# Two SiLU gates from tanh instead of exp, in the tile stage of a hybrid decoder layer on one NeuronCore

## The chip, the cores and the metric

The kernel runs on 1 core of one Trainium2 chip. The metric is the device time of one execution in microseconds (us). The shown times are three runs of the kernel before; the profile is one more execution of it, taken by the hardware profiler.

## What is computed

One layer of a hybrid decoder. 16 meta rows and 1024 prompt rows go through it as one sequence, and 8 sample rows each attend to their own paged cache of 4096 positions. One input projection feeds a Mamba-2 head group and a latent-attention head group; an output projection and a SwiGLU FFN follow. Cut to what the change touches:

```python
def causal_conv(xpad, w, b):
    L = xpad.shape[1] - (CONV_W - 1)
    out = b
    for k in range(CONV_W):
        out = out + xpad[:, k:k + L] * w[k]
    return out
...
    xa = jax.nn.silu(causal_conv(xpad, conv_w, conv_b))
...
    dt = jax.nn.softplus(dt_raw.astype(jnp.float32) + dt_bias.astype(jnp.float32))
...
    y = y.reshape(b, t, SSD_WIDTH) * jax.nn.silu(z.astype(jnp.float32))
```

SiLU is x times the sigmoid of x. It stands twice: behind the convolution (768 columns a row) and on z (512 columns a row). In the same part, dt goes through a softplus, whose last step in the kernel is a logarithm.

## The kernel before, in words

Five blocks run one after the other: the tile stage (about 0 to 448 us of the profiled execution), the prompt's attention (455 to 624), the samples' attention (627 to 1158), the mixing and output projection (1159 to 1290) and the FFN (1290 to the end). In each block every engine has its own program, written out by hand in the order in which it is to run, and semaphores tie the engines together. Nothing reorders it.

The tile stage takes nine tiles: tile 0 with the 16 meta rows and the 8 samples (24 rows), and tiles 1 to 8 with 128 rows each. Tiles 1 to 6 run in a hardware loop of three passes with two tiles a pass; 0, 7 and 8 are written out. For each tile PE makes the projections of the *next* tile (L777, `t_w_in` and `t_xT`) between the turns (L784, transposes against an identity matrix) and the scan's products of the present one. The rest, for tile t:

- ACT (`iteration`): absolute value and exponential for dt (L530, L531), two squares with sums for the latents' norms (L532, L533), the exponential of -z (`t_zex`, L535), the logarithm for dt (L537), then copies out of PSUM by one helper (L455): `t_raw` and `t_z` of the next tile, `t_clT`, `t_xs`, `t_bn`, and later the exponential of minus the convolution of the next tile (`t_ex`, L500), `t_q`, `t_v`, `t_xT` of the tile after that, `t_kT`.
- DVE: the convolution's taps (L650, L652) for the next tile; at the head of a tile the small steps of dt (L666 to L670), then the conv gate: 1 added (L611), reciprocal (L612), product (L674); the scaled latents `t_cq` and `t_lat` (L677, L678), `t_xdt` (L689), the decay differences `t_seg` (L697), then the z gate: L611, L612 on `t_zex` and the product L705; then `norm_x` (L617) of the tile after the next, which waits for POOL's `t_stx` (L353).
- POOL: `t_cz` (L400), the rotary embedding (L386 to L391), `t_ud` (L408), which PE needs for the running sums (L777 `t_ud` and `t_ones`), the masked `t_seg` (L420), and reciprocal square roots (L353).

In the samples' attention, PE makes keys from the cached latents in one long stream: 8 samples, each of 8 groups of pages. For each group PE turns the cached latents, ACT copies them (`s_b_latT_hi`, L1799), PE makes the keys' products in three matmuls for each part (L2062), ACT squares each of the four results out of PSUM (`s_b_ksq`, L1814), DVE sums the squares (L1969). PE can fill a PSUM bank again only when its square is done. Once a sample, ACT's program has the function `rstd` in this stream: it makes the keys' reciprocal norms by a logarithm and an exponential (L1554, L1556):

```python
        self.out(act.activation(self.rs[:, :, :], self.ssq[p][:, :, :], ACT.Ln), "ln_done")
        act.wait_ge(self.S["ln_done"], b + 1)
        self.out(act.activation(self.rs[:, :, :], self.rs[:, :, :], ACT.Exp, scale=-0.5), "rs_ready")
```

An instruction named ACT_TABLE_LOAD stands in ACT's program where the functions that follow need another set of tables than the one in the engine. It is put in when the program is built: the kernel names only the first set, `natural_log_exp_and_others`, at L452.

Of the kernel before, what the change touches and what calls it, by code (L numbers as in the profile page):

```python
# [25 lines left out]
ALU = mybir.AluOpType  # L26
ACT = mybir.ActivationFunctionType
# [13 lines left out]
ODD = META + NS  # L41
# [3 lines left out]
CT = CONV // P  # L45
# [15 lines left out]
CW0 = 3 * 8  # L61
N_TAPS = CW0 + 5
N_ODD_STORES = 7
POOL_TWO, ACT_TWO, DVE_TWO = 16, 2, 24


class Steps:
# [39 lines left out]
def tiles_block(nc, a, s, regions, loads):  # L107
# [10 lines left out]
    ps = ctx.enter_context(nc.psum_tensor("t_ps", [P, 8, 512], F32))  # L118
# [27 lines left out]
    z = [sb(f"z{i}", [P, SW]) for i in range(2)]  # L146
# [11 lines left out]
    conv = sb("conv", [P, CT, P])  # L158
    ex = sb("ex", [P, CT, P])
    zex = sb("zex", [P, SW])  # L160
# [21 lines left out]
    sT = sb("sT", [P, CT, N_TAPS])  # L182
# [8 lines left out]
    up_weights = sem("up_weights")  # L191
    names = """consts a_exp folded up_folded x_squared x_rstd x_normed xT_ready0 xT_ready1 xT_copied0 xT_copied1
    xbc_ready0 xbc_ready1 xbc_copied0 xbc_copied1 z_ready z_copied dq_ready dq_copied kv_ready kv_copied
    halo_done conv_done conv_exp conv_silu z_exp z_silu dt_in dt_exp dt_w dt_ln dt_done ud_ready
    cl_squared cl_rstd cl_normed clT_ready0 clT_ready1 clT_copied0 clT_copied1
    xs_ready bT_ready xs_copied bn_copied acs_ready acs_copied bc_ready bc_taken cb_ready cb_taken
    seg_done seg_exp last_exp decay_in decay_exp cz_ready att_ready xdt_ready xw_ready dx_ready
# [5 lines left out]
    S = {n: sem(n) for n in names}  # L203
# [5 lines left out]
    dve_steps = Steps(sem("dve_steps"), "dve")  # L209
    pool_steps = Steps(sem("pool_steps"), "pool")  # L210

    def out(ins, name):
        ins.then_inc(S[name], 1)
# [236 lines left out]
    def _(act):  # L450
# [3 lines left out]
        def copy(dst, src, name):  # L454
            out(act.activation(dst, src, ACT.Copy), name)  # L455
# [21 lines left out]
        def copy_xbc(t, p):  # L477
            R = rows(t)

            after(act, "halo_done", t)  # L480
            act.wait_ge(S["xbc_ready0"], t + 1)
            copy(raw[p][:, 0:4, 3:3 + R], ps[:, 2, 0:4 * R].rearrange("p (k r) -> p k r", r=R), "xbc_copied0")
            act.wait_ge(S["xbc_ready1"], t + 1)
            copy(raw[p][:, 4:6, 3:3 + R], ps[:, 3, 0:2 * R].rearrange("p (k r) -> p k r", r=R), "xbc_copied1")
            act.wait_ge(S["z_ready"], t + 1)

            after(act, "y_done", t - 1)
            copy(z[p][0:R, :], ps[0:R, 0, :], "z_copied")

        def copy_rest(t, p):  # L490
            R = rows(t)
# [2 lines left out]
            act.wait_ge(S["kv_ready"], t + 1)  # L494
            copy(kv[p][0:R, :], ps[0:R, 2, 0:N_KV], "kv_copied")

        def exp_conv(t):
            R = rows(t)
            act.wait_ge(S["conv_done"], t + 1)
            out(act.activation(ex[:, :, 0:R], conv[:, :, 0:R], ACT.Exp, scale=-1.0), "conv_exp")  # L500

        square_x(0, 0, 0)
        square_x(1, 0, 1)
# [6 lines left out]
        act.activation(rawn[:, 0:4 * P], ps[0:ODD, 4, :], ACT.Copy)  # L510
        copy(rawn[:, 4 * P:], ps[32:32 + ODD, 5, 0:2 * P], "rawn_copied")
        act.wait_ge(S["z_ready"], 1)
        copy(z[0][0:ODD, :], ps[64:64 + ODD, 0, :], "z_copied")
        act.wait_ge(S["dq_ready"], 1)
        copy(dq[0][0:ODD, :], ps[96:96 + ODD, 1, 0:N_DQ], "dq_copied")
        act.wait_ge(S["kv_ready"], 1)
        copy(kv[0][0:ODD, :], ps[32:32 + ODD, 4, 0:N_KV], "kv_copied")
        act.wait_ge(S["sconv_ready"], 1)
        copy(sT[:, :, :], ps[:, 3, 0:CT * N_TAPS].rearrange("p (c r) -> p c r", c=CT), "sconv_copied")
        act.wait_ge(S["xbc_ready0"], 1)  # L520
        copy(raw[0][:, 0:4, 3:3 + ODD], ps[:, 6, 0:4 * ODD].rearrange("p (k r) -> p k r", r=ODD), "xbc_copied0")
        act.wait_ge(S["xbc_ready1"], 1)
# [2 lines left out]
        def iteration(t, c, p, ahead, after_it):  # L525
            R = rows(t)
            C = META if R == ODD else P

            act.wait_ge(S["dt_in"], t + 1)
            act_steps(act, act.activation(dts[0:R, AV, :], dts[0:R, V, :], ACT.Abs))  # L530
            out(act.activation(dts[0:R, U, :], dts[0:R, AV, :], ACT.Exp, scale=-1.0), "dt_exp")  # L531
            act.activation(junk_cl[0:R, 0:QL], dq[p][0:R, SH:N_DQ], ACT.Square, scale=QL ** -0.5, accum_out=stc[0:R, 0:1])  # L532
            out(act.activation(junk_cl[0:R, QL:QL + KL], kv[p][0:R, 0:KL], ACT.Square, scale=KL ** -0.5,  # L533
                               accum_out=stc[0:R, 1:2]), "cl_squared")
            out(act.activation(zex[0:R, :], z[p][0:R, :], ACT.Exp, scale=-1.0), "z_exp")  # L535
            act.wait_ge(S["dt_w"], t + 1)
            out(act.activation(dts[0:R, LN, :], dts[0:R, W, :], ACT.Ln), "dt_ln")  # L537
            if after_it:
                copy_xbc(t + 1, 1 - p)
            act.wait_ge(S["clT_ready0"], t + 1)  # L540
            copy(clT[:, 0:4, 0:R], ps[:, 4, 0:4 * R].rearrange("p (k r) -> p k r", r=R), "clT_copied0")
            act.wait_ge(S["xs_ready"], t + 1)
            copy(xs[0:R, :], ps[0:R, 6, :], "xs_copied")
            act.wait_ge(S["bT_ready"], t + 1)
            copy(clT[:, 4, 0:R], ps[:, 5, 0:R], "clT_copied1")

            nb = 2 if R == ODD else 1
            copy(bn[0:R, 0:nb * P], ps[0:R, 5, P:(1 + nb) * P], "bn_copied")
            act.wait_ge(S["acs_ready"], t + 1)
            act.activation(dts[0:C, EACS, :], ps[0:C, 7, 0:SH], ACT.Exp)  # L550
            copy(dts[0:C, ACS, :], ps[0:C, 7, 0:SH], "acs_copied")
            act.wait_ge(S["bc_ready"], t + 1)
            last = ps[:, 6:8, 0:4 * C].rearrange("p b (h i) -> p b h i", i=C)[:, :, :, C - 1]
            out(act.activation(dts[:, DLAST, :].rearrange("p (b h) -> p b h", b=2), last, ACT.Exp), "last_exp")
            act.wait_ge(S["decay_in"], t + 1)
            out(act.activation(dts[0:C, DEC, :], dts[0:C, DIN, :], ACT.Exp), "decay_exp")
            act.wait_ge(S["seg_done"], t + 1)
            out(act.activation(seg[0:C, :, 0:C], seg[0:C, :, 0:C], ACT.Exp), "seg_exp")
            if ahead:
                square_x(t + 2, c + 1, p)  # L560
            if after_it:
                copy_rest(t + 1, 1 - p)
                exp_conv(t + 1)
            act.wait_ge(S["q_ready"], t + 1)
            copy(q[0:R, :, :].rearrange("p (b h) d -> p b (h d)", b=2), ps[0:R, 4:6, 0:4 * QK], "q_copied")
            act.wait_ge(S["kvu_ready"], t + 1)
            up = ps[0:R, 6:8, :].rearrange("p b (h d) -> p b h d", d=NOPE + VD)
            out(act.activation(ksq[0:R, :, :].rearrange("p (b h) d -> p b h d", b=2), up[:, :, :, 0:NOPE],
                               ACT.Square, scale=QK ** -0.5), "kn_squared")
            free(act, "v", t)  # L570
            copy(v[0:R, :].rearrange("p (b h d) -> p b h d", b=2, d=VD), up[:, :, :, NOPE:NOPE + VD], "v_copied")
            act.wait_ge(S["kr_done"], t + 1)
            out(act.activation(junk_kr[0:R, :], kr[0:R, :], ACT.Square, scale=QK ** -0.5,
                               accum_out=stq[0:R, 4 * H:4 * H + 1]), "kr_squared")
            act.wait_ge(S["q_roped"], t + 1)
            out(act.activation(qsq[0:R, :, :], q[0:R, :, :], ACT.Square, scale=QK ** -0.5), "q_squared")
            if ahead:
                copy_xT(t + 2)
            act.wait_ge(S["y_done"], t + 1)
            for g in range(SG):  # L580
                w = SW // SG
                ins = act.activation(junk_y[0:C, g * w:(g + 1) * w], y[0:C, g * w:(g + 1) * w], ACT.Square,
                                     scale=w ** -0.5, accum_out=sty[0:C, g:g + 1])
            out(ins, "y_squared")
            free(act, "kT", t)
            for j, b in ((0, 5), (1, 4)):
                act.wait_ge(S[f"kT_ready{j}"], t + 1)
                copy(kT[:, 4 * j:4 * j + 4, 0:R], ps[0:QK, b, 0:4 * R].rearrange("p (h r) -> p h r", r=R), f"kT_copied{j}")

        exp_conv(0)  # L590
        iteration(0, 0, 0, True, True)
        act.wait_ge(stored["odd"], 16 * N_ODD_STORES)
        with act.Fori(0, 3) as i:
# [12 lines left out]

    @block.vector
    def _(dve):
        def add_one_reciprocal(ap):

            dve_steps(dve, dve.tensor_scalar(ap, ap, 1.0, None, ALU.add))  # L611
            dve_steps(dve, dve.reciprocal(ap, ap))  # L612

        def norm_x(t, p):
            R = rows(t)
# [45 lines left out]
        def iteration(t, p, ahead, after_it):  # L661
            R = rows(t)
# [6 lines left out]

            out(dve.scalar_tensor_tensor(out=dts[0:R, W1, :], in0=dts[0:R, W, :], scalar=-1.0, in1=dts[0:R, U, :],  # L670
                                         op0=ALU.add, op1=ALU.subtract), "dt_w")
            dve.wait_ge(S["conv_exp"], t + 1)
            add_one_reciprocal(ex[:, :, 0:R])
            out(dve.tensor_tensor(out=conv[:, :, 0:R], in0=conv[:, :, 0:R], in1=ex[:, :, 0:R], op=ALU.mult), "conv_silu")  # L674
            dve.wait_ge(S["cl_rstd"], t + 1)
            free(dve, "lat", t)
            dve.tensor_scalar(cq[0:R, :], dq[p][0:R, SH:N_DQ], stc[0:R, 2:3], None, ALU.mult)  # L677
# [1 line left out]
                                         op0=ALU.mult, op1=ALU.mult), "cl_normed")  # L679
# [7 lines left out]
                                         op0=ALU.mult, op1=ALU.mult), "dt_done")  # L687
# [8 lines left out]
            for h in range(SH):  # L696
# [3 lines left out]
            dve.wait_ge(S["cb_ready"], t + 1)  # L700
            out(dve.tensor_tensor(out=cbm[0:C, :, 0:C], in0=ps[0:C, 5, 2 * P:2 * P + 2 * C].rearrange("p (g i) -> p g i", g=SG),
                                  in1=bc(upper[0:C, 0:C], SG, 1), op=ALU.mult), "cb_taken")
            dve.wait_ge(S["z_exp"], t + 1)
            add_one_reciprocal(zex[0:R, :])
            out(dve.tensor_tensor(out=z[p][0:R, :], in0=z[p][0:R, :], in1=zex[0:R, :], op=ALU.mult), "z_silu")  # L705
            if ahead:
                norm_x(t + 2, p)
            if after_it:
# [2087 lines left out]
```

## Time and profile before

| what | value |
|---|---|
| runs, us | 2068.72, 2067.61, 2065.2 (median 2067.61) |
| profiled execution: span from the first to the last instruction | 2057.1 us |
| median of the runs above that span | 10.5 us |
| mean granted TensorE clock | 0.985 |
| PE busy | 1963.1 us (95% of the span) |
| DVE, ACT, POOL busy | 1199.2 us, 625.1 us, 636.7 us |

The page gives no device time for the profiled execution apart from its span, so the 10.5 us is what lies around the span by the runs. PE is busy for nearly all of it; what another engine does shows in the time only where PE waits for it, so a reader looks first for the waits of PE in each stage, and then for what the named engine did just before.

### The profile page before, as it was taken

What the parts mean: (1) busy time and instruction counts of PE and PEld (TensorE: products, weight loads), DVE (VectorE), ACT (ScalarE), POOL (GpSimd) and SP (SyncE); (2) the same over time, 40 slices, a digit from 0 to 9 for tenths busy, and PEclk for the clock granted to TensorE, in tenths of its full rate; (3) what the DMA queues carried; (4) which work ended last, traced back from release to release, by engine and by line L of the source; (5) the groups of instructions that cost most, each with busy time, mean ns of one, the idle gap of its engine ahead of it and who ended that gap; (6) DMA issues with size and microseconds to landing.
All of it is one profiled execution on the core that took longest, in us unless ns stands there. A gap on an engine that the chain in (4) does not pass through costs nothing. (4 is left out here: it accounts for less than half of the span.)

```text
span 2057.1 us, 35140 instructions
## 1 busy us (share of the span) xinstructions
PE 1963.1 (95%) x13151; PEld 1589.9 (77%) x13151; DVE 1199.2 (58%) x2028; ACT 625.1 (30%) x1313; POOL 636.7 (31%) x582
## 2 busy tenths in 40 slices
PE   7999999769999999999999899999999999999998
PEld 4666666546667777777777687889988998899887
DVE  5676666746765856666667655545444544444444
ACT  2323332315444445444444421211111111111110
POOL 2333444330005533333324432422322232223211
PEclk9999999979999999999999999999999999999999
DMA  6111111165411114332223210221022102210202
GB/s 230 22 40 39 44 39 39 47 152 133 102 51 37 22 47 146 96 92 66 64 64 88 104 42 22 82 62 42 21 61 61 41 20 61 61 40 21 61 20 83
DMA packets 181134, 132.05 MB, mean 64 GB/s; under 512 B 61821, under 2 KB 166062, under 8 KB 180886
## 3 DMA queue, kind: packets, MB, share of 16 engines
q1 hardware_dynamic: 179830, 129.38, 22.1%
q0 software_dynamic: 144, 1.08, 0.3%
q8 instruction: 73, 1.20, 0.2%
q14 instruction: 47, 0.39, 0.1%
q10 hardware_dynamic: 1040, 0.00, 0.0%
HBM read 110.81 MB, written 19.65 MB: 63 GB/s over the span
## 5 line engine op out<-in xcount | busy, mean ns | idle before, releaser
L2684 PE MATMUL sm_ps<-nT_hi,f_gu_hi 128*128 128x344 f32 x1056 | 337.6, 320 | 2.8 <-DVE f_e L2643 2.5
L2684 PE MATMUL sm_ps<-nT_hi,f_gu_lo 128*128 128x344 f32 x1056 | 337.0, 319 | 0.0
L2684 PE MATMUL sm_ps<-nT_lo,f_gu_hi 128*128 128x344 f32 x1056 | 336.9, 319 | 0.0
L1870 POOL TENSOR_TENSOR s_b_latT<-s_b_latT_hi,s_b_latT_lo 128x1024 f32<-128x1024 f32 x64 | 154.0, 2406 | 324.1 <-DVE s_b_latT_lo L1942 324.1
L1969 DVE TENSOR_REDUCE s_b_ssq<-s_b_ksq 128x8 f32<-128x512 f32 x256 | 172.4, 684 | 114.4 <-ACT s_b_ksq L1814 112.4
L1814 ACT ACTIVATE s_b_ksq<-sm_ps 128x512 f32<-128x512 f32 x256 | 153.1, 598 | 204.5 <-PE sm_ps L2062 167.3
L2062 PE MATMUL sm_ps<-s_b_wk_hi,s_b_latT_hi 128*128 128x512 f32 x512 | 207.0, 404 | 5.3 <-ACT s_b_ksq L1814 5.2
L2684 PEld LDWEIGHTS sm_ps<-nT_hi,f_gu_hi 128*128 128x128 f32 x1056 | 198.5, 188 | 4.1 <-DVE f_e L2643 2.8
L2062 PE MATMUL sm_ps<-s_b_wk_hi,s_b_latT_lo 128*128 128x512 f32 x512 | 200.9, 392 | 0.0
L2062 PE MATMUL sm_ps<-s_b_wk_lo,s_b_latT_hi 128*128 128x512 f32 x512 | 200.1, 391 | 0.0
L2684 PEld LDWEIGHTS sm_ps<-nT_lo,f_gu_hi 128*128 128x128 f32 x1056 | 198.1, 188 | 0.4
L2684 PEld LDWEIGHTS sm_ps<-nT_hi,f_gu_lo 128*128 128x128 f32 x1056 | 198.4, 188 | 0.0
L2628 DVE TENSOR_TENSOR h<-sm_ps,h 128x1024 f32<-128x1024 f32 x88 | 107.8, 1224 | 144.5 <-PE sm_ps L2713 144.5
L2639 DVE TENSOR_SCALAR f_e<-f_e 128x344 f32<-128x344 f32 x66 | 28.1, 426 | 226.0 <-ACT f_e L2592 226.0
L2640 DVE RECIPROCAL f_e<-f_e 128x344 f32<-128x344 f32 x66 | 152.0, 2303 | 2.2
L2548 POOL TENSOR_TENSOR f_hid_lo<-f_e,f_hid_hi 128x344 fp32r<-128x344 f32 x66 | 61.5, 932 | 280.0 <-ACT f_hid_hi L2600 280.0
L2713 PE MATMUL sm_ps<-f_wd_hi,f_hid_hi 128*128 128x512 f32 x352 | 140.2, 398 | 0.2 <-issue 0.2
L2713 PE MATMUL sm_ps<-f_wd_lo,f_hid_hi 128*128 128x512 f32 x352 | 138.7, 394 | 0.0
L2713 PE MATMUL sm_ps<-f_wd_hi,f_hid_lo 128*128 128x512 f32 x352 | 138.6, 394 | 0.0
L2137 POOL TENSOR_TENSOR f_gu_lo<-gu_raw,f_gu_hi 128x1024 fp32r<-128x1024 f32 x44 | 106.5, 2441 | 87.1 <-ACT f_gu_hi L2133 86.7
L777 PE MATMUL t_ps<-t_w_in,t_xT 128*128 128x512 f32 (+2 forms) x384 | 130.8, 497 | 0.0
L2062 PEld LDWEIGHTS sm_ps<-s_b_wk_hi,s_b_latT_hi 128*128 128x128 f32 x512 | 96.6, 189 | 27.6 <-issue 6.6
(377 smaller groups left out, 3534.1 us busy)
## 6 DMA issues: line engine op xcount, KB each, us to landing
p_latn<-in_cache_kv_latent SPq DMA_DIRECT2D x256, 128.0 KB, 2.0
gu_raw<-in_w_gate SPq DMA_DIRECT2D x22, 512.0 KB, 4.1
gu_raw<-in_w_up SPq DMA_DIRECT2D x22, 512.0 KB, 5.3
f_wd_raw<-in_w_down SPq DMA_DIRECT2D x11, 1024.0 KB, 5.1
t_w_in<-in_w_in SPq DMA_DIRECT2D x8, 980.0 KB, 10.6
t_x<-in_x_prompt SPq DMA_DIRECT2D x8, 512.0 KB, 4.4
p_krn<-in_cache_k_rope SPq DMA_DIRECT2D x256, 16.0 KB, 1.8
w_raw<-in_w_out SPq DMA_DIRECT2D x8, 512.0 KB, 7.0
```

The costliest lines, as they stand in the source:

```text
L777: ins = pe.matmul(dst, l, r, start=(n == 0), stop=(n == len(lhsT) - 1))
L1814: out(act.activation(ksq[j % 2][:, :], ps[:, 3 + j % 2, :], ACT.Square, scale=QK ** -0.5), "sq_done")
L1870: out(pool.tensor_tensor(out=flat(latT), in0=flat(latT_hi).bitcast(F32), in1=flat(latT_lo).bitcast(F32), op=ALU.add), "sum_done")
L1969: out(dve.tensor_reduce(ssq[p][:, GP * g + j, :], by_head(ksq[j % 2][:, :], NOPE), AXX, ALU.add), "red_done")
L2062: ins = pe.matmul(ps[:, 3 + j % 2, :], l[g % 2][:, c, j, :], w[:, c, :], start=(c == 0 and l is latT_hi and w is wk_hi), stop=(c == 1 and ...
L2137: pool.tensor_tensor(out=self.lo[p][:, j, :, :], in0=self.raw[:, j, :, :], in1=self.hi[p][:, j, :, :].bitcast(F32), op=ALU.subtract).then_ ...
L2548: out(pool.tensor_tensor(out=hid_lo[q][:, fi, cols], in0=e[c][:, :], in1=hid_hi[q][:, fi, cols].bitcast(F32), op=ALU.subtract), "hid_lo_done")
L2628: out(dve.tensor_tensor(out=rows_, in0=ps[0:R, bank:bank + 2, :], in1=rows_, op=ALU.add), "h_added")
L2639: dve_steps(dve, dve.tensor_scalar(e[c][:, :], e[c][:, :], 1.0, None, ALU.add))
L2640: dve_steps(dve, dve.reciprocal(e[c][:, :], e[c][:, :]))
L2684: ins = pe.matmul(ps[:, bank + j, 0:W], w[fi][:, j, k, :], x[:, k, cols], start=(k == 0 and w is gu_hi and x is nT_hi), stop=(k == KD - 1 ...
L2713: ins = pe.matmul(ps[0:R, bank + c, :], x[q][:, fi, col:col + R], w[:, fi, cols], start=(fi == 0 and w is wd_hi and x is hid_hi), stop=(fi ...
```

## The change

Both gates are written as x/2 (1 + tanh(x/2)). The halves are made where a copy or a weight is made anyway: z is copied out of PSUM with a scale of 0.5, and the convolution's weights and bias are halved in the copy of `t_sT` in the prologue, which becomes two copies, since other columns of it stay as they are. ACT then makes the tanh of what lies there, and DVE has one operation, (tanh + 1) times x/2, in place of an addition, a reciprocal and a product. In ACT's order of a tile the tanh of z now stands behind the logarithm. `DVE_TWO` is the number of DVE's counted steps in two tiles, smaller now that two of three steps of each gate are gone.

```diff
-POOL_TWO, ACT_TWO, DVE_TWO = 16, 2, 24
+POOL_TWO, ACT_TWO, DVE_TWO = 16, 2, 16
...
             after(act, "y_done", t - 1)
-            copy(z[p][0:R, :], ps[0:R, 0, :], "z_copied")
+            out(act.activation(z[p][0:R, :], ps[0:R, 0, :], ACT.Copy, scale=0.5), "z_copied")
...
-        def exp_conv(t):
+        def tanh_conv(t):
             R = rows(t)
             act.wait_ge(S["conv_done"], t + 1)
-            out(act.activation(ex[:, :, 0:R], conv[:, :, 0:R], ACT.Exp, scale=-1.0), "conv_exp")
+            out(act.activation(ex[:, :, 0:R], conv[:, :, 0:R], ACT.Tanh), "conv_tanh")
...
-        copy(sT[:, :, :], ps[:, 3, 0:CT * N_TAPS].rearrange("p (c r) -> p c r", c=CT), "sconv_copied")
+        turned_taps = ps[:, 3, 0:CT * N_TAPS].rearrange("p (c r) -> p c r", c=CT)
+        act.activation(sT[:, :, 0:CW0], turned_taps[:, :, 0:CW0], ACT.Copy)
+        out(act.activation(sT[:, :, CW0:N_TAPS], turned_taps[:, :, CW0:N_TAPS], ACT.Copy, scale=0.5), "sconv_copied")
...
-            out(act.activation(zex[0:R, :], z[p][0:R, :], ACT.Exp, scale=-1.0), "z_exp")
             act.wait_ge(S["dt_w"], t + 1)
             out(act.activation(dts[0:R, LN, :], dts[0:R, W, :], ACT.Ln), "dt_ln")
+            out(act.activation(zex[0:R, :], z[p][0:R, :], ACT.Tanh), "z_tanh")
...
-        def add_one_reciprocal(ap):
-
-            dve_steps(dve, dve.tensor_scalar(ap, ap, 1.0, None, ALU.add))
-            dve_steps(dve, dve.reciprocal(ap, ap))
+        def gate(dst, tanh):
+
+            return dve.scalar_tensor_tensor(out=dst, in0=tanh, scalar=1.0, in1=dst, op0=ALU.add, op1=ALU.mult)
...
-            dve.wait_ge(S["conv_exp"], t + 1)
-            add_one_reciprocal(ex[:, :, 0:R])
-            out(dve.tensor_tensor(out=conv[:, :, 0:R], in0=conv[:, :, 0:R], in1=ex[:, :, 0:R], op=ALU.mult), "conv_silu")
+            dve.wait_ge(S["conv_tanh"], t + 1)
+            out(gate(conv[:, :, 0:R], ex[:, :, 0:R]), "conv_silu")
...
-            dve.wait_ge(S["z_exp"], t + 1)
-            add_one_reciprocal(zex[0:R, :])
-            out(dve.tensor_tensor(out=z[p][0:R, :], in0=z[p][0:R, :], in1=zex[0:R, :], op=ALU.mult), "z_silu")
+            dve.wait_ge(S["z_tanh"], t + 1)
+            out(gate(z[p][0:R, :], zex[0:R, :]), "z_silu")
```

The programs as built differ in more than that. ACT in the tile stage, from the dt exponential of a tile to the copy of the next tile's z (`t_zex` is the gate's buffer for z, `t_dts` holds dt's small steps), before:

```order
L531 ACTIVATE t_dts<-t_dts 128x8
L532 ACTIVATE t_junk_cl,t_stc<-t_dq 128x384
L533 ACTIVATE t_junk_cl,t_stc<-t_kv 128x256
L535 ACTIVATE t_zex<-t_z 128x512
L537 ACTIVATE t_dts<-t_dts 128x8
L481 REGISTER_ALU
L455 ACTIVATE t_raw<-t_ps 128x4x128
```

and in the changed program:

```order
L533 ACTIVATE t_dts<-t_dts 128x8
L534 ACTIVATE t_junk_cl,t_stc<-t_dq 128x384
L535 ACTIVATE t_junk_cl,t_stc<-t_kv 128x256
L538 ACT_TABLE_LOAD
L538 ACTIVATE t_dts<-t_dts 128x8
L539 ACT_TABLE_LOAD
L539 ACTIVATE t_zex<-t_z 128x512
L481 REGISTER_ALU
L455 ACTIVATE t_raw<-t_ps 128x4x128
```

The logarithm and the z function have changed places, and a table load stands ahead of each of the two. The same pair stands in all nine tiles, 18 loads, and one more ahead of the first tanh of the convolution (L500). Then ACT in the samples' attention, around `rstd`, whose source lines are not edited (in the changed program their numbers are one lower), before:

```order
L1814 ACTIVATE s_b_ksq<-sm_ps 128x512 x4
L1818 ACTIVATE s_b_scs_2608<-sm_ps 128x128
L1554 ACTIVATE s_b_rs<-s_b_ssq_2602 128x256
L1556 ACTIVATE s_b_rs<-s_b_rs 128x256
L1799 ACTIVATE s_b_latT_hi<-sm_ps 128x2x256 x2
```

and in the changed program:

```order
L1813 ACTIVATE s_b_ksq<-sm_ps 128x512 x4
L1817 ACTIVATE s_b_scs_2553<-sm_ps 128x128
L1553 ACT_TABLE_LOAD
L1553 ACTIVATE s_b_rs<-s_b_ssq_2547 128x256
L1555 ACT_TABLE_LOAD
L1555 ACTIVATE s_b_rs<-s_b_rs 128x256
L1798 ACTIVATE s_b_latT_hi<-sm_ps 128x2x256 x2
```

Here too a load stands ahead of each of the two functions, once for each of the eight samples: 16 loads. With the one at L452 the changed program executes 36 table loads, where the one before executes 1. None stands in the prompt's attention or in the FFN. DVE at the z gate (`t_cbm` is the masked C-B product), before:

```order
L701 TENSOR_TENSOR t_cbm<-t_ps,t_upper 128x256
L611 TENSOR_SCALAR t_zex<-t_zex 128x512
L92 REGISTER_ALU
L612 RECIPROCAL t_zex<-t_zex 128x512
L92 REGISTER_ALU
L705 TENSOR_TENSOR t_z<-t_z,t_zex 128x512
L616 REGISTER_ALU
L617 TENSOR_SCALAR t_x<-t_x,t_stx 128x1024
```

and in the changed program:

```order
L701 TENSOR_TENSOR t_cbm<-t_ps,t_upper 128x256
L613 SCALAR_TENSOR_TENSOR t_z<-t_zex,t_z 128x512
L617 REGISTER_ALU
L618 TENSOR_SCALAR t_x<-t_x,t_stx 128x1024
```

Two operations of DVE are gone here, and two more in the same way at the conv gate. The orders of PE, POOL and SP are the same in both programs.

## Rows read from the trace of the kernel before

**Rows 1.** The page's header: the span.

```profile
span 2057.1 us, 35140 instructions
```

**Rows 2.** PE's waits, 45 to 400 us: engine waited for; total us, times, longest.

```profile
PE t_ps L777 <- POOL t_ud L408: 9.4, 6, 1.7
...
PE t_ps L777 <- ACT t_xT L455: 3.7, 6, 0.6
```

**Rows 3.** Windows: us; PE, PEld, DVE, ACT, POOL busy; PE clock, DMA share, GB/s.

```profile
189.00:236.00 47.00, 44.19 (x229) 31.43 (x228) 32.11 (x67) 14.89 (x39) 19.15 (x30) 1.00 0.14 42
640.00:1160.00 520.00, 512.62 (x4195) 404.35 (x4193) 339.50 (x630) 251.59 (x491) 190.66 (x85) 1.00 0.26 69
```

**Rows 4.** DVE groups, 45 to 449 us: count, busy us, mean ns, idle before.

```profile
L612 DVE RECIPROCAL t_ex<-t_ex 128x768 f32<-128x768 f32 x8 | 39.6, 4953 | 0.3
L612 DVE RECIPROCAL t_zex<-t_zex 128x512 f32<-128x512 f32 x8 | 26.8, 3353 | 0.3
```

**Rows 5.** The only table load: duration min/median/max in ns, start.

```profile
L452 ACT ACT_TABLE_LOAD  x1: 1283/1283/1283, 0.8 to 0.8; - x1
```

**Rows 6.** Timeline of a steady tile: start us, us, engine, instruction, [idle before, releaser].

```profile
231.99 0.60 ACT L455 ACTIVATE t_z<-t_ps 128x512 f32<-128x512 f32 x1 [6.38 <-PE t_ps L777]
...
233.60 0.69 DVE L689 TENSOR_TENSOR t_xdt<-t_ps,t_dts 128x512 f32<-128x512 f32 x1 [1.64 <-ACT t_xs L455]
...
234.83 1.98 PE L777 MATMUL t_ps<-t_ud,t_ones 128*128 128x512 f32 x4 [1.66 <-POOL t_ud L408]
```

**Rows 7.** Timeline behind the z gate of that tile, POOL and DVE.

```profile
243.19 0.56 POOL L353 TENSOR_TENSOR t_stx<-t_stx,t_mhalf 128x1 f32<-128x1 f32 x1
...
243.99 0.75 DVE L617 TENSOR_SCALAR t_x<-t_x,t_stx 128x1024 f32<-128x1024 f32 x1
```

**Rows 8.** Timeline at the head of tile 8, POOL and PE.

```profile
409.01 0.70 POOL L353 TENSOR_TENSOR t_stc<-t_stc,t_mhalf 128x2 f32<-128x2 f32 x1
...
415.86 0.90 PE L784 MATMUL t_ps<-t_ident,t_cq 128*128 128x128 f32 x3 [9.07 <-DVE t_lat L678]
```

**Rows 9.** Timeline at the head of tile 0, ACT and PE.

```profile
46.23 0.60 ACT L455 ACTIVATE t_z<-t_ps 128x512 f32<-128x512 f32 x1 [0.46 <-PE t_ps L777]
...
48.91 0.62 PE L777 MATMUL t_ps<-t_ud,t_ones 16*128 16x64 f32 x4 [0.97 <-DVE t_xdt L689]
```

**Rows 10.** Samples: PE's waits (640 to 1160 us); timeline of ACT and PE.

```profile
PE sm_ps L2062 <- ACT s_b_ksq L1814: 5.2, 7, 1.1
...
838.16 0.42 ACT L1554 ACTIVATE s_b_rs<-s_b_ssq 128x256 f32<-128x256 f32 x1
...
839.89 0.60 ACT L1814 ACTIVATE s_b_ksq<-sm_ps 128x512 f32<-128x512 f32 x1
...
840.01 0.39 PE L2062 MATMUL sm_ps<-s_b_wk_lo,s_b_latT_hi 128*128 128x512 f32 x1
840.24 0.39 PE L2062 MATMUL sm_ps<-s_b_wk_hi,s_b_latT_lo 128*128 128x512 f32 x1
840.64 0.47 PE L2062 MATMUL sm_ps<-s_b_wk_hi,s_b_latT_hi 128*128 128x512 f32 x1
```

**Rows 11.** The pause of PE that follows the eighth place, timeline.

```profile
1172.36 0.27 PE L1657 MATMUL sm_ps<-ident,s_b_mxp 128*8 128x128 f32 x1 [2.85 <-DVE s_b_mxp L1598]
```

**Rows 12.** Windows (as rows 3), and the pause ahead of the last.

```profile
635.00:638.50 3.50, 3.50 (x10) 2.73 (x9) 3.35 (x5) 1.24 (x3) 2.11 (x3) 0.52 0.05 5
1171.00:1173.00 2.00, 0.65 (x4) 0.56 (x5) 1.97 (x3) 0.00 (x0) 0.38 (x1) 1.00 0.76 266
...
399.61 2.02 PE L777 MATMUL t_ps<-t_xw,t_bn 128*128 128x512 f32 x2 [2.21 <-DVE t_y L719]
...
401.00:403.00 2.00, 0.63 (x1) 0.00 (x0) 1.25 (x2) 0.85 (x4) 1.92 (x2) 0.50 0.00 0
```

**Rows 13.** Two neighbouring L2062 matmuls in the first window of rows 12.

```profile
636.37 0.63 PE L2062 MATMUL sm_ps<-s_b_wk_lo,s_b_latT_hi 128*128 128x512 f32 x1
636.80 0.63 PE L2062 MATMUL sm_ps<-s_b_wk_hi,s_b_latT_lo 128*128 128x512 f32 x1
```

More of the change, by code:

```diff
@@ L193, in tiles_block @@
     xbc_ready0 xbc_ready1 xbc_copied0 xbc_copied1 z_ready z_copied dq_ready dq_copied kv_ready kv_copied
-    halo_done conv_done conv_exp conv_silu z_exp z_silu dt_in dt_exp dt_w dt_ln dt_done ud_ready
+    halo_done conv_done conv_tanh conv_silu z_tanh z_silu dt_in dt_exp dt_w dt_ln dt_done ud_ready
     cl_squared cl_rstd cl_normed clT_ready0 clT_ready1 clT_copied0 clT_copied1
@@ L512, in _ @@
         act.wait_ge(S["z_ready"], 1)
-        copy(z[0][0:ODD, :], ps[64:64 + ODD, 0, :], "z_copied")
+        out(act.activation(z[0][0:ODD, :], ps[64:64 + ODD, 0, :], ACT.Copy, scale=0.5), "z_copied")
         act.wait_ge(S["dq_ready"], 1)
@@ L562, in iteration @@
                 copy_rest(t + 1, 1 - p)
-                exp_conv(t + 1)
+                tanh_conv(t + 1)
             act.wait_ge(S["q_ready"], t + 1)
@@ L588, in iteration @@
                 copy(kT[:, 4 * j:4 * j + 4, 0:R], ps[0:QK, b, 0:4 * R].rearrange("p (h r) -> p h r", r=R), f"kT_copied{j}")
-        exp_conv(0)
+        tanh_conv(0)
         iteration(0, 0, 0, True, True)
```

## The prediction

> **What bounds the kernel now.** The first view is the page: the span is 2057.1 us [rows 1], and PE is busy in 95% of it, so time is won or lost only where PE waits. I chose to go stage by stage from there. The windows show the two stages that the built program changes. In one steady tile of 47.00 us PE is busy for 44.19 and DVE for 32.11; in the samples' stream PE is busy for 512.62 of 520.00 us at a clock of 1.00 [rows 3]. The reader should see two things: in the tiles DVE has 15 us to spare, so DVE work saved is not time saved; and the samples' stream has 7 us of slack for PE in 520.
>
> The second view is PE's waits in the tile stage. Two of them are near the gates: six times PE waits for POOL's `t_ud`, 9.4 us in all, and six times for ACT's `t_xT`, 3.7 us in all [rows 2]. The third view is the timeline around these waits, to see which chain comes last when the gate is short; the fourth is PE's waits in the samples' stream, where only 5.2 us in seven waits go to ACT's squares [rows 10].
>
> **The change, what it gives.** On DVE the two reciprocals go, 4.95 us and 3.35 us in each of eight tiles [rows 4], 66 us busy with nothing but reciprocals. The additions go too, and the product becomes one operation of the same size, which I count as costing what the product cost. How much of it PE sees is the question.
>
> *Conv gate, tiles 1 to 6.* The gate ends some 5 us sooner, POOL's chain behind it too (`t_cz`, the rotary part, `t_ud`), so the wait of 1.66 us for `t_ud` goes. But PE needs `t_xdt` for the same products. That comes from DVE at 233.60 + 0.69 = 234.29, and waits for ACT's `t_xs`, which stands behind ACT's copy of z at 231.99, which waits for PE's own projections [rows 6]. None of that moves. PE started at 234.83, and the handover is about 0.05, so 0.49 us is gained and the rest turns into a wait for `t_xdt`. With six such waits [rows 2]: **2.9 us**.
>
> *z gate.* It ends 3.8 us sooner, but `norm_x` behind it waits for POOL's `t_stx`, ready at 243.19 + 0.56 = 243.75, where DVE started at 243.99 [rows 7]. So the convolution behind it, its function on ACT, the rotary part of q on POOL and the copies of `t_xT` all come 0.2 us sooner, and PE does wait for `t_xT`, six times [rows 2]. 6 x 0.2 = **1.2 us**.
>
> *Tile 8.* No projections of a next tile are left to cover the gate, and PE waits 9.07 us for `t_lat` [rows 8]. Without the reciprocal and the addition DVE is through the gate before POOL's norm at 409.01 + 0.70 = 409.71 is there; `t_cq` and `t_lat` follow in about 1.4 us, and PE starts at about 411.1 in place of 415.86: **4.8 us**, as all that follows, up to the end of the block, hangs on it.
>
> *Tile 0.* Here ACT has no slack. Two table loads of 1283 ns [rows 5], 2.57 us, come ahead of its copies; 0.46 us of idle time before the copy of z takes some of it, and `t_xs` and `t_xdt` come late by the rest, and PE waits for `t_xdt` already [rows 9]. That is **2.1 us lost**. In tiles 1 to 7 the same two loads lie inside ACT's idle 6.38 us before the copy of z [rows 6], and cost nothing while ACT keeps that cover; without it they would cost 2.57 us in each. The logarithm comes 1.3 us later, at about 225.8 in that tile, ahead of DVE's use of it. The load ahead of the first tanh of the convolution, and the second copy of `t_sT`, I count at nothing: ACT idles there for the convolution.
>
> Tile stage: 2.9 + 1.2 + 4.8 - 2.1 = **6.8 us gained.**
>
> **What the change costs elsewhere.** The 16 loads in the samples' attention. At 838.16 ACT makes the logarithm, right behind a square, with no idle time before or after; the next square starts at 839.89 and ends at 840.49. PE, whose matmul at 840.24 follows that at 840.01 by 0.23, would be free at 840.47 and starts the next at 840.64, when that square is done [rows 10]. So PE has no slack at this place, and the two loads, each ahead of a function of `rstd`, fall on it whole. 2 x 1.283 = 2.57 us; neighbours in ACT's timeline overlap a little at their ends, and a load between them may end that, so I take 2.65. PE's stream does not recover it, since PE is the bound there. Seven of the eight places stand in that stream: 7 x 2.65 = **18.6 us lost.** The eighth is at the end of the stream, where DVE has 1.2 us and 2.5 us operations to do before its maxima; PE waits for these 2.85 us in any case [rows 11], and ACT's output is not what that chain waits for: nothing.
>
> *The clock.* A pause of PE may bring down its clock. The rows go both ways: behind the pause of 2.21 us the clock stood at 0.50, half speed, which is 1.2 of 2.4 GHz; behind that of 2.85 us it stayed at 1.00 [rows 11, 12]. What a stretch at half clock costs in the same stream is seen at 635.0 to 638.5, granted 0.52 [rows 12]: neighbouring matmuls are 0.43 us apart there [rows 13] and 0.23 at full clock [rows 10], and eight of them make 1.6 us. The two bounds are nothing and 7 x 1.6 = 11.2 us. In five pauses of 1.9 to 3.0 us in this trace two fell; by that share 0.4 x 11.2 = **4.5 us lost**, and I take that.
>
> Bounds of the price of a place: below, the 7 us of all slack of PE in the stream can take 1 us of each, so 1.6 us; above, a load that holds ACT for twice its own row, 5.2 us.
>
> The Trainium skill speaks against this change (page "ScalarE: Activation LUTs", section on table sets, the hidden batching unit): tanh shares a set with exp, ln shares one with exp, and a program that alternates between sets pays a load each time. The order of the built program agrees. Its section on what ACT_TABLE_LOAD costs gives 1283 ns, which rows 5 show too, and adds 1380 ns to drain the engine, 2.66 us for every switch. By it a place would cost 5.3 us; no row of this trace has work right in front of a load, so the trace can't say.
>
> **Sum.** 18.6 + 4.5 - 6.8 = 16.3 us more: a span of 2073.4 us against the 2057.1 of the profiled execution. The median of the runs is 10.5 us above that span, and I keep this: **2083.9 us.** What one can tell from no change here is about 0.2%, or 4.1 us.
>
> **Rivals.**
>
> (A) *As forecast*, between no clock loss and all of it, and with 1 us more or less on the tiles: 2067.6 + 18.6 - 6.8 = 2079.4, to 2090.6; 2076 to 2093 in all. Chance 0.66.
>
> (B) *A switch holds ACT for about 2.6 us, not 1.28*. Then a place costs 5.2, seven 36.4, and pauses as long as that bring the clock down each time, 11.2. Tile 0 loses 5.2 - 0.46 = 4.7; in tile 8 ACT is late with its copies of `t_clT` and the gain falls to about 2; the steady tiles still hide 5.2 in 6.38. Tiles: 2.9 + 1.2 + 2 - 4.7 = 1.4 gained. Time: 2067.6 + 36.4 + 11.2 - 1.4 = 2113.8. For it: nothing in the trace shows a load between two busy functions. Against: the one load takes 1.28 us. Chance 0.16. The page's figure, 2.66 us for a switch, would give nearly this.
>
> (C) *Faster: the loads don't reach PE.* If ACT could catch up between the squares (it is busy for 252 of 520 us [rows 3]) and PE had banks to go on with, the samples' stream would keep its time and the tiles' gain stay: 2067.6 - 6.8 = 2060.8. It decides at a price below (6.8 - 4.1) / 7 = 0.4 us for a place; from 0.4 to (6.8 + 4.1) / 7 = 1.6 us the result is no change. Against it is PE's wait for a square at this very place. Chance 0.06; for no change 0.09.
>
> (D) *Faster: DVE sets the pace of the tiles* by chains that the waits don't show, and 66 us of reciprocals come off to a good part; with half of it, less the 23 us of the samples, 2058. Against: 15 us of DVE's 47 in a tile are idle [rows 3]. Chance 0.03.
>
> **How the numbers follow.** The time is (A)'s. Its own range is 2076 to 2093. Slower is (A) and (B), 0.82; faster (C) and (D), 0.09; no change 0.09. The range has to reach above to (B), since (A) alone holds too little: 2073 to 2114. Left out are (C), (D), most of the no-change case and the tail over (B), together 0.2.
>
> **What the changed kernel's profile would show.** 36 table loads of about 1.28 us. In the samples' stream PE's waits for the squares grow from 5.2 us to about 24, seven of them near 2.6 us or a little more; with (B) near 5, with (C) no more than before. Stretches of clock at 0.5 behind some of these seven pauses, each with matmuls 0.43 apart. In the steady tiles PE waits for `t_xdt`, 1.2 us, where it waited for `t_ud`, and the tile's period falls by 0.7 us. In tile 8 the wait for `t_lat` is about 4.3 us, not 9.07; in tile 0 the wait for `t_xdt` is 3.1, not 0.97. The attention of the prompt and the FFN take as long as before. The prediction is wrong if PE has a free bank at those seven places, if a switch costs more than its load, or if the steady tiles gain more than 1 us each, which would mean that I took the wrong chain for the next one.

## The result, and the profile after

The changed kernel takes 2087.5 us (median of 4 runs, 2079.03 to 2093.73), the kernel before 2066.4 us (4 runs, 2064.89 to 2068.72). The ratio is 1.0093 with a 95% interval of 1.0066 to 1.0121: slower, as forecast, and 3.6 us from the forecast 2083.9. The forecast difference was 16.3 us; the medians make it 21.1 us and the ratio 19.2. Its profiled execution is the quickest of the four: 2079.03 us of device time, a span of 2077.3 us, 20.2 us more than that of before [rows 1].

The page of the changed kernel, header and busy times:

```profile
span 2077.3 us, 35116 instructions
...
PE 1966.3 (95%) x13151; PEld 1592.1 (77%) x13151; DVE 1118.7 (54%) x1992; ACT 672.3 (32%) x1349; POOL 637.1 (31%) x582
```

DVE works 80.5 us less than before (1199.2) and the kernel is slower. ACT works 47.2 us more: 35 more table loads of 1.283 us are 44.9 of them. Table loads by line, each with its duration and its first and last start:

```profile
L538 ACT ACT_TABLE_LOAD  x9: 1283/1283/1283, 44.0 to 409.4; - x9
...
L539 ACT ACT_TABLE_LOAD  x9: 1283/1283/1283, 45.5 to 410.9; - x9
...
L1553 ACT ACT_TABLE_LOAD  x8: 1283/1283/1283, 705.3 to 1178.8; - x8
...
L1555 ACT ACT_TABLE_LOAD  x8: 1283/1283/1283, 707.1 to 1180.6; - x8
```

These rows don't say yet what a load costs PE. For that, here are PE's waits, first of 45 to 400 us, where the first three rows answer to [rows 2], then of 640 to 1180 us, answering to [rows 10]:

```profile
PE t_ps L776 <- DVE t_xdt L689: 12.6, 8, 2.7
PE t_ps L783 <- DVE t_state L738: 4.4, 7, 1.3
PE t_ps L776 <- issue: 2.5, 6, 0.4
...
PE sm_ps L2061 <- ACT s_b_ksq L1813: 24.0, 14, 2.7
```

In the tiles PE no longer waits for `t_ud` or `t_xT`; `t_xdt` has taken the place of the first. In the samples' stream the wait for the squares has gone from 5.2 us in 7 waits to 24.0 in 14. One of the seven new ones, in the timeline of ACT and PE (start us, us, instruction, idle before):

```profile
705.35 1.28 ACT L1553 ACT_TABLE_LOAD   x1
706.64 0.42 ACT L1553 ACTIVATE s_b_rs<-s_b_ssq 128x256 f32<-128x256 f32 x1
707.08 1.28 ACT L1555 ACT_TABLE_LOAD   x1
708.38 0.42 ACT L1555 ACTIVATE s_b_rs<-s_b_rs 128x256 f32<-128x256 f32 x1
708.70 1.07 ACT L1798 ACTIVATE s_b_latT_hi<-sm_ps 128x512 fp32r<-128x512 f32 x2
709.65 1.09 ACT L1813 ACTIVATE s_b_ksq<-sm_ps 128x512 f32<-128x512 f32 x2
...
707.33 0.39 PE L2061 MATMUL sm_ps<-s_b_wk_hi,s_b_latT_lo 128*128 128x512 f32 x1
710.40 0.47 PE L2061 MATMUL sm_ps<-s_b_wk_hi,s_b_latT_hi 128*128 128x512 f32 x1 [2.69 <-ACT s_b_ksq L1813]
```

The reader is to see that ACT never pauses from 705.35 on, that the square comes late by the two loads, and that the next matmul of PE is the first that needs its bank. The tile stage, in three places that answer to [rows 6, 8, 9]: tile 0, a steady tile, tile 8.

```profile
50.22 1.08 PE L776 MATMUL t_ps<-t_ud,t_ones 16*128 16x64 f32 x4 [2.72 <-DVE t_xdt L689]
...
228.01 1.28 ACT L539 ACT_TABLE_LOAD   x1
...
234.22 0.60 ACT L488 ACTIVATE t_z<-t_ps 128x512 f32<-128x512 f32 x1 [3.53 <-PE t_ps L776]
...
235.83 0.69 DVE L689 TENSOR_TENSOR t_xdt<-t_ps,t_dts 128x512 f32<-128x512 f32 x1 [6.26 <-ACT t_xs L455]
...
236.78 1.96 PE L776 MATMUL t_ps<-t_ud,t_ones 128*128 128x512 f32 x4 [1.38 <-DVE t_xdt L689]
...
411.93 0.90 PE L783 MATMUL t_ps<-t_ident,t_cq 128*128 128x128 f32 x3 [4.42 <-DVE t_lat L678]
```

**Where the 20.2 us are.** I compared starts of the same instruction. The first matmul of the prompt's attention comes 3.94 us sooner than before (451.46, 455.40): the tiles' gain. At the head of the samples' stage it is 3.81 (623.04, 626.85); by the first `rstd` only 0.55 is left (705.35, 705.90). PE waits for nothing new in between; in windows of 2 us from 620 to 640 the clock is at half for 10.2 us in all, against 3.4 before, and half of the difference is 3.4 us. At the last group of scores (L1651, 1178.27 against 1159.24) the kernel is 19.03 us late, so the seven places and what went with them took 19.6 us. When the FFN begins it is still 19.03 us late (1308.82 against 1289.79), and the FFN adds 1.2, from a stretch at half clock that is shown further down.

### The profile page after: what moved, and what is told of

It reads as the page before. It is cut to its first block and busy times, and to the rows that moved or that the text cites. A ratio compares the mean times of both kernels' runs of the same rounds, so it can differ in the third digit from the quotient of the medians.

```text
span 2077.3 us, 35116 instructions
## 1 busy us (share of the span) xinstructions
PE 1966.3 (95%) x13151; PEld 1592.1 (77%) x13151; DVE 1118.7 (54%) x1992; ACT 672.3 (32%) x1349; POOL 637.1 (31%) x582
```

## The experiments

Each ratio is to the kernel before, run in turns on the same chip. The profile shows only one execution, so I read waits and loads from it, and times from the medians.

**Control.** The kernel before, unchanged.

> The kernel before, once more, as its own control. The theory of the clock (the spread of the runs is half-clock stretches that a pause of PE brings down in some executions and not in others) expects a median of 2064 to 2069 us, and runs whose spans go up as their mean granted clock goes down: a run with a span of 2065 should show a clock near 0.977, where the profiled 2057.1 us had 0.985. The rival (the profiled execution is short for another reason) expects the clock to be 0.985 in all of them.

2067.32 us (11 runs, 2063.84 to 2069.49), ratio 1.0003 (0.9994 to 1.0012). The spans of these runs go from 2062.1 to 2067.8, with clocks of 0.979 to 0.981, and the device time is 1.7 us above the span in each. So the 10.5 us between the median and the profiled span of before are 1.7 us around the span and 8.8 us of luck in that execution, which had 0.985. The expected 0.977 was too low, the direction right. By the mean clock c the time at half clock is 2 (1 - c) times the span: 62 us at 0.985, 83 us at 0.980, and the 21 us more at half clock cost about half of that.

**No loads in the samples.** The changed kernel with one load more at the end of the tile stage, after which the samples need none (21 loads in all):

```diff
         iteration(8, 4, 0, False, False)
+        act.preload_act_table_set("natural_log_exp_and_others")
```

> The changed kernel with one table load put at the end of the tile stage, so that logarithm and exponential of the samples need no load: 20 loads in place of 36 and 16 fewer on the samples' stream. My theory (the 14 loads in the stream fall on PE, 2.8 us for two, and what is left of the change is worth what the tile stage gained, 3.9 us) expects PE's waits for the squares to go back from 24.0 to about 5.2 us in seven waits, the prompt's attention to start at 451.5 as in the changed kernel, and a time 19.6 us and some 3 to 9 us of clock less than the changed kernel: 2059 to 2066 us, ratio to before 0.996 to 1.000. The rival (the samples' loss comes from elsewhere, the clock or the stage's later start against its transfers) expects waits above 15 us still and 2075 to 2090 us.

2059.43 us (7 runs), ratio 0.9966 (0.9951 to 0.9981). Its waits of PE for the squares, 640 to 1200 us:

```profile
PE sm_ps L2062 <- ACT s_b_ksq L1814: 5.2, 7, 1.1
```

The wait is what it was before, and one line turns a loss of 0.9% into a gain of 0.3%. 28 us lie between the two kernels by the medians and 26 by the ratios, 18.8 of them in this row; the rest is not in a wait of this stream.

**The loads alone.** The kernel before with two loads ahead of each logarithm of the samples:

```diff
     def rstd(self, act, b, p):
+        act.preload_act_table_set("exp_and_others")
+        act.preload_act_table_set("natural_log_exp_and_others")
         act.wait_ge(self.S["ssq_done"], b + 1)
```

> The kernel before, with two table loads (another set and back) put directly ahead of each of the eight logarithms in the samples' stage; tiles as before. My theory expects each of the seven places to cost PE 2.8 us, 19.6 us in all, plus about 1 at the eighth and 2 to 10 us of half-clock stretches: 2087 to 2097 us, ratio 1.010 to 1.015, PE's waits for the squares about 24 us in the profile. The rival (a switch holds ACT for 2.66 us, which a load of the same slot twice in a row would show too) expects 40 us more. The second rival (in the changed kernel much of the 20 us comes from tiles that arrive at other times) expects under 12 us.

2093.82 us (4 runs), ratio 1.0125 (1.0109 to 1.0141): 27.9 us by the medians. The waits grew by 19.0 us, as in the changed kernel, with tiles that are those of before. The clock took most of the rest. Its waits, and the windows (columns as in rows 3) around the first, the second and the fifth place:

```profile
PE sm_ps L2064 <- ACT s_b_ksq L1816: 24.2, 14, 2.7
...
704.00:734.00 30.00, 26.20 (x215) 20.63 (x214) 22.96 (x41) 16.00 (x29) 11.37 (x6) 1.00 0.17 36
772.00:802.00 30.00, 26.61 (x185) 20.71 (x184) 19.82 (x35) 15.00 (x27) 7.50 (x4) 0.94 0.40 105
...
977.00:1007.00 30.00, 26.61 (x195) 20.65 (x184) 17.13 (x30) 14.42 (x26) 7.17 (x3) 0.89 0.41 107
```

At 0.94 the window has (1 - 0.94) x 2 x 30 = 3.6 us at half clock. In six of seven places the clock fell behind the pause of 2.7 us, once twice. Seven stretches of 3.4 us cost about 1.7 us each, 12 us in this execution, the longest of the four (span 2096.9 us; the others 2088.1 to 2092.8). In the changed kernel's profile the pauses are as long and it fell behind one of seven, the fifth, the window that holds it at 0.87 and the one before at 1.00:

```profile
912.00:925.00 13.00, 10.28 (x71) 8.03 (x70) 8.36 (x18) 8.23 (x15) 2.75 (x2) 1.00 0.42 106
982.00:995.00 13.00, 10.32 (x64) 7.83 (x63) 7.94 (x17) 7.09 (x13) 2.38 (x1) 0.87 0.42 108
```

So the same pause in the same stream can bring the clock down or leave it. These are single executions of two kernels. The changed kernel's other runs have clocks of 0.974 to 0.977 where the profiled one has 0.982, and spans 8 to 15 us longer; they have no trace, so in which places their clock fell is not shown.

**Half the pause.** The kernel before with one load in place of two. It loads the set that is already in the engine:

> The kernel before with one load of the same set ahead of each logarithm of the samples' stage, half the pause of loads_in_before. My theory (a load costs its 1.28 us plus 0.07 and PE has no slack there) expects 7 x 1.35 = 9.5 us on the stream in the profile, apart from the clock. On the clock: if a pause of 1.35 us brings it down as rarely as the kernel's own short ones, the time is 2075 to 2078 us; if it falls as in loads_in_before (six of seven places, 1.7 us each), 2085 to 2088 us. The theory that a drain belongs to a switch expects 19 us or more on the stream.

```diff
     def rstd(self, act, b, p):
+        act.preload_act_table_set("natural_log_exp_and_others")
```

2076.69 us (5 runs), ratio 1.0062 (1.0049 to 1.0075). PE's waits, and the window around one place:

```profile
PE sm_ps L2063 <- ACT s_b_ksq L1815: 15.1, 14, 1.4
...
775.00:795.00 20.00, 17.89 (x154) 14.14 (x143) 14.09 (x30) 11.54 (x22) 4.80 (x2) 1.00 0.40 104
```

9.9 us more wait in seven places, 1.41 us a load, and the clock is at 1.00 around each of the seven. Two loads cost 2.3 times what one costs by the medians (27.9 against 12.1 us): the load's own price doubles, and the rest fits the clock's, which was not seen to fall with one load.

**The gates without any switch.** The changed kernel with exp in place of tanh: its gates are (exp(x/2) + 1) x/2 and not SiLU, every instruction keeps its place and size, and of the loads only that at L452 is left.

```diff
-            out(act.activation(ex[:, :, 0:R], conv[:, :, 0:R], ACT.Tanh), "conv_tanh")
+            out(act.activation(ex[:, :, 0:R], conv[:, :, 0:R], ACT.Exp), "conv_tanh")
...
-            out(act.activation(zex[0:R, :], z[p][0:R, :], ACT.Tanh), "z_tanh")
+            out(act.activation(zex[0:R, :], z[p][0:R, :], ACT.Exp), "z_tanh")
```

> The changed kernel with exp in place of tanh in both gates, so the gates are (exp(x/2) + 1) x/2, not SiLU; every instruction has its place and size, and no load but the first is left. My theory expects the tile stage to gain over the kernel before 2.2 us in the steady tiles and 4.9 in tile 8, as the changed kernel does, and to lose nothing in tile 0: attention starts at about 448.3 against 455.40, time 2055 to 2063 us, ratio 0.994 to 0.998. The rival (the loads also slow the steady tiles and tile 8, though they lie in ACT's idle time) expects the steady tiles' period to fall below 46.75 us, and 3 us or more on top. A second rival (VectorE's work is itself the pace) expects a period below 45.

2062.26 us (12 runs), ratio 0.9972 (0.9962 to 0.9983). The timeline of PE at the heads of tiles 1, 7 and 8:

```profile
98.85 1.52 PE L776 MATMUL t_ps<-t_ud,t_ones 128*128 128x512 f32 x3 [1.46 <-DVE t_xdt L689]
...
378.82 1.52 PE L776 MATMUL t_ps<-t_ud,t_ones 128*128 128x512 f32 x3 [1.38 <-DVE t_xdt L689]
...
413.95 0.90 PE L783 MATMUL t_ps<-t_ident,t_cq 128*128 128x128 f32 x3 [4.43 <-DVE t_lat L678]
```

Six tiles take 279.97 us, 46.66 each, and in the changed kernel 280.04 (96.76 to 376.80). So the twelve loads of the steady tiles cost nothing, and neither do those of tile 8. The attention did not start at 448.3 but at 454.7: in windows of 2 us the clock is at half for 13.6 us between 46 and 90 us, which the profile of before does not have, and half of that is 6.8 us. By the intervals it is no faster than loads_out_of_samples.

**Tile 0 by the exponential.** On top of loads_out_of_samples, tile 0 keeps exponential, addition and reciprocal on the halved values.

```diff
+            if R == ODD:
+                out(act.activation(zex[0:R, :], z[p][0:R, :], ACT.Exp, scale=-2.0), "z_tanh")
+            else:
+                out(act.activation(zex[0:R, :], z[p][0:R, :], ACT.Tanh), "z_tanh")
...
+            if odd:
+                dve_steps(dve, dve.tensor_scalar(tanh, tanh, 1.0, None, ALU.add))
+                dve_steps(dve, dve.reciprocal(tanh, tanh))
+                return dve.scalar_tensor_tensor(out=dst, in0=tanh, scalar=2.0, in1=dst, op0=ALU.mult, op1=ALU.mult)
```

> The kernel of loads_out_of_samples, with both gates of tile 0 made by exponential, addition and reciprocal from the halved values, so that no load stands at the head of tile 0. My theory (two loads there hold PE for 1.3 us by the timeline, 2.72 us of wait in place of 0.97) expects PE's wait for t_xdt in tile 0 back at about 1 us and a time 1 to 3 us less than loads_out_of_samples: 2056 to 2059 us, ratio 0.995 to 0.9965. The rival (what is lost in tile 0 is the clock, which falls in any case behind the pauses there) expects no difference, 2059 to 2062 us.

2056.64 us (5 runs), ratio 0.9963 (0.9950 to 0.9976). PE's wait in tile 0 is 0.97 us again. I ran it a second time, beside z_copy_last:

> The kernel of tile0_by_exp once more on the same chip as z_copy_last, to compare them side by side. If its first result holds, its median is 2055 to 2059 us and its ratio to before 0.995 to 0.9975; z_copy_last then lies 1 to 4 us below it by my theory, or at it by the rival.

2061.29 us (11 runs), ratio 0.9986 (0.9975 to 0.9996). The two intervals just touch. The kernel is faster than before both times, but its worth against loads_out_of_samples is not settled: the trace shows 1.75 us less wait, and the medians differ by more than that between two runs of one kernel.

**Only tile 8.** As tile0_by_exp, but with all tiles except 8 by the exponential (the same condition stands in DVE's program), so 5 loads in all.

```diff
-            if R == ODD:
+            if not (isinstance(t, int) and t == 8):
```

> As tile0_by_exp, but only tile 8 has the tanh gates and all others the exponential ones: 5 loads in all. My theory expects PE's wait of 9.07 us at tile 8 to fall to 4.4 as in the changed kernel, the steady tiles to keep their 47.05 us, and a time 4.9 us less than before and 2.2 us more than tile0_by_exp: 2059 to 2062 us, ratio 0.997 to 0.998. The rival (the gain at tile 8 is taken back by a later stage) expects 2064 us or more.

2061.9 us (11 runs), ratio 0.9987 (0.9978 to 0.9996). Tile 8's wait is 4.42 us, and the steady tiles are those of before. The ratio makes 2.7 us where the trace gives 4.65 less wait; the interval reaches to 4.5.

**Two orders of ACT's copies.** In the changed kernel `t_xdt` is what ends PE's wait in each tile. I moved ACT's copy of z, which stands ahead of that chain, first behind `t_xs`, then behind the running sums too.

```diff
             copy(xs[0:R, :], ps[0:R, 6, :], "xs_copied")
+            if after_it:
+                copy_z(t + 1, 1 - p)
```

> As tile0_by_exp, with ACT's copy of the next tile's z moved behind its copy of t_xs. My theory (in the changed kernel the chain z copy, t_clT, t_xs, t_xdt is the last to release PE in each tile, 1.38 to 1.46 us of wait) expects t_xs and t_xdt 0.4 to 0.5 us sooner, PE's wait for t_xdt near 1.0 us, a steady period of about 46.2 us in place of 46.65, and 3 to 4 us less in all: 2053 to 2056 us. The rival (PE then waits for the late z copy or for another chain) expects no gain, or a loss of up to 3 us.

2059.1 us (6 runs), ratio 0.9967 (0.9954 to 0.9980), against 0.9963 of tile0_by_exp: no gain. And then:

> As tile0_by_exp, with ACT's copy of the next tile's z behind the copies of t_xs, t_clT, t_bn and the running sums (L455, t_dts), which z_copy_behind_xs showed to be the next to release PE. My theory expects every copy that PE waits for here 0.4 to 0.5 us sooner, PE's wait at t_ud down from 1.38 to 1.46 us to about 1.0, a steady period of 46.2 us and 3 to 4 us less than tile0_by_exp in the profile apart from the clock. The rival (PE itself, or the late z copy, ends last) expects the wait and the period as they are, or a new wait behind z_copied.

2060.37 us (11 runs), ratio 0.9975 (0.9964 to 0.9986), against 0.9986 (0.9975 to 0.9996) for tile0_by_exp_again beside it: 0.1%, and the intervals overlap. PE's waits at this place in the first and then in the second, 45 to 400 us:

```profile
PE t_ps L791 <- ACT t_dts L455: 11.3, 8, 1.5
```

```profile
PE t_ps L791 <- DVE t_xdt L704: 10.2, 8, 1.4
...
142.20 0.60 ACT L455 ACTIVATE t_clT<-t_ps 128x512 f32<-128x512 f32 x1 [3.96 <-PE t_ps L798]
...
142.70 0.59 ACT L455 ACTIVATE t_xs<-t_ps 128x512 f32<-128x512 f32 x1
143.32 0.69 DVE L704 TENSOR_TENSOR t_xdt<-t_ps,t_dts 128x512 f32<-128x512 f32 x1 [6.22 <-ACT t_xs L455]
```

First another copy of ACT (the running sums, `t_dts`) ended PE's wait at the same time. With z's copy behind that one too, ACT's chain begins when PE's own turns are done (142.20), and about 0.1 us a tile is all there was. My theory of the next chain named the right instructions, and its 0.4 to 0.5 us were wrong.

## Why the prediction was right

**The samples' loads** are the cause, shown both ways: taken out, the wait goes (24.0 to 5.2 us); put into the kernel before, it comes (5.2 to 24.2). Predicted 18.6 us in seven places, measured 18.8. The reasoning that gave it was one row: PE's next matmul started just when the square ended [rows 10], so there was no slack to spend.

**The eighth place.** Predicted to cost nothing, for a pause of 2.85 us that PE has in any case [rows 11]. It cost nothing, though on the way there was more than that pause. The late ACT first held up a product of the mixing (L2431), where the kernel is 21.53 us late (1162.91 before). Six us later it is 17.79 us late, since the pause was not there any more (L1656 starts at 1190.15, 1172.36 before). When the FFN begins it is 19.03 us late, just as at the last group of scores. The last 1.2 us are of the FFN's clock, which fell near a pause of 2.16 us, where in the profile of before it held behind one of 2.52. The changed kernel's matmuls at the mixing, at the FFN's begin and at that pause, with the window around it:

```profile
1184.44 0.80 PE L2431 MATMUL sm_ps<-w_hi,m_mix_hi 128*128 128x512 f32 x1 [3.04 <-POOL m_mix_lo L2220]
...
1308.82 0.40 PE L2683 MATMUL sm_ps<-nT_hi,f_gu_hi 128*128 128x344 f32 x1 [0.32 <-PEq L2442]
...
1327.08 0.44 PE L2683 MATMUL sm_ps<-nT_hi,f_gu_hi 128*128 128x344 f32 x1 [2.16 <-DVE f_e L2642]
...
1326.00:1332.00 6.00, 4.92 (x21) 4.93 (x22) 4.96 (x6) 0.84 (x2) 0.92 (x1) 0.72 0.64 175
```

At 0.72 this window has 3.4 us at half clock. gates_without_loads, which has no load there, has 6.8 us at half clock in the same part (1310 to 1318), so such a stretch comes there without any switch too.

**The clock** was the term with the largest error. Predicted 4.5 us, from two falls in five pauses. In the profiled execution it was one fall, 1.7 us, in the places; the other three runs are 8 to 15 us longer than the profiled one, at clocks of 0.974 to 0.977, and in loads_in_before seven stretches were counted, 12 us, a little above the upper bound of 11.2. The share taken between the bounds was too low for the median run: by the medians and the ratio the kernel lost 19 to 21 us, and waits and tiles account for 13 of them (18.8 less the 5.8 below).

**The tiles.** Predicted 6.8 us gained, in the profile 3.94: 4.85 and 2.23 gained, 1.31 and 1.84 lost. Without the 1.84, which is clock, it is 5.8.
- *Tile 8*: predicted 4.8, measured 4.85 (375.88 to 415.86 before, 376.80 to 411.93 after).
- *Steady tiles*: predicted 2.9 + 1.2, measured 282.27 - 280.04 = 2.2. The z gate's part came: the wait for `t_xT` went from 0.63 to 0.42 us of issue. The step that failed is "0.49 us is gained", times "six such waits". It failed twice. The handover of 0.05 us is that from POOL's `t_ud`; from the end of DVE's `t_xdt` to PE's start it is 0.26 us (235.83 + 0.69 = 236.52, and PE starts at 236.78), so in the tile that I read 0.28 us was gained (a wait of 1.66 us before, 1.38 after). And I read one tile and multiplied. The tiles alternate, and in each second one `t_xdt` was as late as `t_ud` already. Before, PE and DVE in such a tile:

```profile
187.81 1.96 PE L777 MATMUL t_ps<-t_ud,t_ones 128*128 128x512 f32 x4 [1.46 <-POOL t_ud L408]
...
186.86 0.69 DVE L689 TENSOR_TENSOR t_xdt<-t_ps,t_dts 128x512 f32<-128x512 f32 x1 [2.04 <-ACT t_xs L455]
```

 `t_xdt` ends at 187.55, and with the same 0.26 us PE starts at 187.81 in any case. Three tiles gained 0.28 us here, three nearly nothing, and all six 0.2 from the z gate: together the 2.2.
- *Tile 0*: predicted 2.1 lost. The wait grew by 1.75 us (0.97 to 2.72), the start by 1.31. By tile 1 the changed kernel is 3.15 us late. The other 1.84 go with a stretch of 6.8 us at half clock at 46 to 56 us, and this comes in other executions without loads there too (loads_in_before has it, and one more at 80 to 90): it is not the change's.

**The starting value.** "The median of the runs is 10.5 us above that span, and I keep this" took luck of one execution for what lies around a span, which is 1.7 us. It did no harm, since only the difference was added to the median, but a sum made against an execution at 0.985 leaves out the stretches that the median has. The 20.2 us between the two profiles are luck in part as well: 1.8 (tile 0), 3.3 (head of the samples' stage) and 1.2 us (FFN) are clock that the profile of before was spared, and the places themselves had one fall.

**The rivals.** (B), a switch that holds ACT for 2.6 us, is refuted: in the changed kernel two switches cost PE 2.7 us (18.8 us over seven places), one load in one_load_a_place costs 1.41, and behind a load the next function starts 0.01 to 0.02 us after its row ends. The Trainium skill's figure of 2.66 us for every switch (page "ScalarE: Activation LUTs", section on what ACT_TABLE_LOAD costs) is not what this kernel pays; its 1283 ns is in every one of 36 rows. (C), loads that don't reach PE, is refuted by the 18.8 us. (D), DVE as the pace, is refuted by gates_without_loads: 81 us of DVE's work gone, 0.28% of the time gained.

## What to carry to other kernels

A function from another table set is paid where the engine that loads has no slack, and that can be a stage that the edit doesn't touch: list the loads of the whole built program, and look at each for how long the releasing engine could be late. One load at the boundary between stages, so that the second needs none, made this change a gain (0.9966) where it was a loss (1.0093). Two profiles are two single executions: compare the stretches at half clock in them before putting their difference down to the edit. And before multiplying one tile's gain by the number of tiles, read the next tile too.

## What was not expected of the hardware

Behind a pause of 2.7 us in a dense stream TensorE's clock can fall to half for about 3.4 us, or stay: it fell behind six of seven such pauses in the profile of loads_in_before and behind one of seven in that of the changed kernel. What decides it, no run here shows. Behind the seven pauses of 1.4 us of one_load_a_place it never fell. The runs of the kernel before spread over 5 to 11 us within a series (2058.97 us at a clock of 0.985 to 2069.92 at 0.979 in the widest), the four runs of the changed kernel over 14.7, so a kernel that adds such pauses gets slower and, by these four runs, less even.
